# Prompt states of a Mamba-2 scan as three fp32r products, and the decay clamp on ScalarE

## What was changed

The token-major B tile and the two decayed x tiles are rounded to fp32r on ScalarE (`btok_hi`, `xw_hi`) and their rests are made on VectorE (`btok_lo`, `xw_lo`). Each fp32 state product becomes three fp32r products that accumulate in one bank. The clamp moves from VectorE to ScalarE: `min(v - acs, 0)` becomes `Relu(acs - v)`, and the exponential takes a scale of -1. The three exponentials go from t = 24, 25, 27 to t = 25, 26, 27, behind the gate's tanh.

```diff
     xws, _ = sb("xws", [64, 512], F32R, used["xw"][0] + 2 * 2048)
+    xw_lo, _ = sb("xw_lo", [P, 2, 512], F32R, used["xw"][0])
+    btok_lo, _ = sb("btok_lo", [P, 2, NS], F32R, used["btok"][0])
...
+    btok_hi, at = sb("btok_hi", [P, 2, NS], F32R, at)
+    xw_hi = [sb("xw_hi0", [P, 512], F32R, used["offe"][0])[0], sb("xw_hi1", [P, 512], F32R, used["xwe"][0])[0]]
...
                 wait(pool, "h0_product", DB * g)
+                pool.wait_ge(sem("prompt_state"), g + 1)
                 pool.dma_start(xwe[:, :].bitcast(F32), outer_dram.rearrange("t y n -> (t y) n")).then_inc(sem("outer_landed"), 16)
...
             def seg_exp(c, g):
+                t0, n = TOK[c]
+                act.wait_ge(sem("heads_ready"), g + 1)
+                if c == 0:
+                    act.wait_ge(sem("acs_landed"), g * 64 + 64)
+                for j in range(HG):
+                    v = abc[0:n, j, t0:t0 + n]
+                    last = nc.scalar.activation(v, v, ACT.Relu, scale=-1.0, bias=gtv[0:n, ACS + c, j:j + 1])
+                last.then_inc(sem("seg_clamped"), 1)
                 act.wait_ge(sem("seg_clamped"), g * 3 + (c + 1))
-                t0, n = TOK[c]
                 v = abc[0:n, :, t0:t0 + n]
-                nc.scalar.activation(v, v, ACT.Exp).then_inc(sem("seg_exp"), 1)
+                nc.scalar.activation(v, v, ACT.Exp, scale=-1.0).then_inc(sem("seg_exp"), 1)
...
-                        copy(btok[:, 0:2, :], s0[:, 0:256].rearrange("p (c n) -> p c n", c=2))
+                        copy(btok_hi[:, :, :], s0[:, 0:256].rearrange("p (c n) -> p c n", c=2))
...
+                    if t == 3:
+                        act.wait_ge(sem("xw_ready"), g * 3 + 2)
+                        wait(act, "off2_added", g)
+                        wait(act, "h0_product", DB * g)
+                        for c in range(2):
+                            copy(xw_hi[c][:, :], xw[:, c, :]).then_inc(sem("xw_rounded"), 1)
...
-                    if t in (24, 25, 27):
-                        seg_exp((24, 25, 27).index(t), n)
                     if t in (24, 25):
                         z_tanh(t - 24, n, chunk_at(g, 23), par)
+                    if t in (25, 26, 27):
+                        seg_exp(t - 25, n)
...
-            def clamp(c, g):
-
-                t0, n = TOK[c]
-                if c == 0:
-                    dve.wait_ge(sem("acs_landed"), g * 64 + 64)
-                for j in range(HG):
-                    v = abc[0:n, j, t0:t0 + n]
-                    last = ts(v, v, gtv[0:n, ACS + c, j:j + 1], 0.0, ALU.subtract, ALU.min)
-                last.then_inc(sem("seg_clamped"), 1)
-
...
                     if t == 4:
                         dve.wait_ge(sem("btok_ready"), g + 1)
+                        tt(btok_lo[:, :, :], s0[:, 0:256].rearrange("p (c n) -> p c n", c=2), btok_hi[:, :, :].bitcast(F32),
+                           ALU.subtract).then_inc(sem("btok_split"), 1)
+                        for c in range(2):
+                            dve.wait_ge(sem("xw_rounded"), g * 2 + c + 1)
+                            tt(xw_lo[:, c, :], xw[:, c, :], xw_hi[c][:, :].bitcast(F32), ALU.subtract).then_inc(sem("xw_split"), 1)
...
                     if t == 7:
                         dve.wait_ge(sem("x2_turned"), g + 1)
+                        dve.wait_ge(sem("ht_ready"), g + 1)
...
+            def state_product(bank, c):
+
+                mm(bank[:, :], btok_hi[:, c, :], xw_hi[c][:, :], start=True, stop=False)
+                mm(bank[:, :], btok_hi[:, c, :], xw_lo[:, c, :], start=False, stop=False)
+                return mm(bank[:, :], btok_lo[:, c, :], xw_hi[c][:, :], start=False, stop=True)
...
-                        pe.wait_ge(sem("btok_ready"), g + 1)
+                        pe.wait_ge(sem("btok_split"), g + 1)
...
-                        pe.wait_ge(sem("xw_ready"), g * 3 + 2)
-                        mm(s1[:, :], btok[:, 0, :], xw[:, 0, :], **one).then_inc(sem("ht_ready"), 1)
+                        pe.wait_ge(sem("xw_split"), g * 2 + 2)
+                        state_product(s1, 0).then_inc(sem("ht_ready"), 1)
...
-                        mm(s3[:, :], btok[:, 1, :], xw[:, 1, :], **one).then_inc(sem("prompt_state"), 1)
+                        state_product(s3, 1).then_inc(sem("prompt_state"), 1)
```

More of the change, by code:

```diff
@@ L1528, in side_work @@
                         z_silu(t - 25, n, 1 - par, par)
[L1529 to L1536, removed]
+                    if t == 23:
+                        if isinstance(n, int) and n == 0:
+                            dve.wait_ge(sem("dec_ready"), 1)
+                        dve.tensor_copy(gtv[:, :, :], tokv[:, :, ds(n * HG, HG)]).then_inc(sem("heads_ready"), 1)
+                        dve.wait_ge(sem("heads_ready"), n + 1)
             split(1 + LEAD, (1 + LEAD) % 4)
```

## What the kernel has to compute

```python
acs = jnp.cumsum(dt * a.reshape(N_GROUPS, HEADS_PER_GROUP), axis=2)
seg = jnp.exp(jnp.where(causal, acs[:, :, :, None] - acs[:, :, None, :], -jnp.inf))
xdt = x * dt[..., None]
cb = jnp.einsum('bcqgn,bcsgn->bcqsg', cm, bm)
y_diag = jnp.einsum('bcqsgj,bcsgjp->bcqgjp', cb[..., None] * seg, xdt)
decay = jnp.exp(acs[:, :, -1:] - acs)
states = jnp.einsum('bcsgn,bcsgjp->bcgjpn', bm, xdt * decay[..., None])
```

## Baseline

| | before |
|---|---|
| time, median of 3 | 2355.98 us |
| profiled execution, its own time | 2355.64 us |
| its span | 2353.9 us |
| TensorE matmul busy | 2346.1 us (100%), 19158 instructions |
| VectorE busy | 1651.4 us (70%) |
| ScalarE busy | 1060.0 us (45%) |
| granted clock of TensorE | 1.00 |
| from 300 to 400 us | PE 100.00, DVE 87.55, ACT 47.54 us busy |

### Its profile

The page is one execution under the profiler, slowest core; times in us unless marked ns, Lnnn a source line. Parts: engine busy times, 40 slices in busy tenths (PEclk is TensorE's granted clock), DMA queues, the critical chain, the costliest instruction groups (busy, mean ns, idle before and its releaser), DMA issues.

```text
span 2353.9 us, 49580 instructions
## 1 busy us (share of the span) xinstructions
PE 2346.1 (100%) x19158; PEld 2299.7 (98%) x19158; DVE 1651.4 (70%) x3109; ACT 1060.0 (45%) x1583; POOL 109.2 (5%) x202
## 2 busy tenths in 40 slices
PE   9999999999999999999999999999999999999999
PEld 9999999999999999999999999999999999999998
DVE  7798988979888878798956555765555555544444
ACT  6453544535444445646633333554334333333333
POOL 1000000000000002101300000000000000000000
PEclk9999999999999999999999999999999999999999
DMA  7676767677676678566876765555555555555543
GB/s 215 199 225 206 242 189 216 212 214 235 189 225 212 206 239 241 152 194 177 250 204 193 205 211 182 182 171 161 162 169 160 170 162 159 174 197 168 169 159 117
DMA packets 546113, 453.95 MB, mean 193 GB/s; under 512 B 31184, under 2 KB 520112, under 8 KB 545408
## 3 DMA queue, kind: packets, MB, share of 16 engines
q1 hardware_dynamic: 525936, 406.23, 57.4%
q0 software_dynamic: 13392, 34.33, 4.5%
q10 hardware_dynamic: 6624, 11.18, 1.4%
HBM read 412.01 MB, written 38.81 MB: 192 GB/s over the span
## 4 chain that ended last, share of the span: by engine, by line
PE 97%; DVE 2%; issue 0%; ACT 0%; POOL 0%; DVEq 0%; ACTq 0%; POOLq 0%
PE acc L2097 30%; PE acc L2098 29%; PE acc L2099 29%; PE side L2084 1%; PE side L2183 1%; PE side L2235 1%; PE side L2107 0%; DVE cacc L1343 0%; PE side L2400 0%; PE side L2366 0%; PE side L2217 0%; PE acc L2579 0%; PE side L2579 0%; PE side L2577 0%; PE side L2578 0%
## 5 line engine op out<-in xcount | busy, mean ns | idle before, releaser
L1298 DVE TENSOR_TENSOR w_lo<-raw,w_hi 128x1024 fp32r<-128x1024 f32 (+2 forms) x692 | 830.2, 1207 | 513.2 <-ACT w_hi L793 507.7
L793 ACT ACTIVATE w_hi<-raw 128x1024 fp32r<-128x1024 f32 (+2 forms) x692 | 716.6, 1045 | 850.9 <-PE acc L2099 828.4
L2097 PE MATMUL acc<-h_hi,w_hi 128*128 128x288 f32 x3344 | 999.5, 299 | 0.0
L2099 PE MATMUL acc<-h_hi,w_lo 128*128 128x288 f32 x3344 | 986.0, 295 | 0.0
L2098 PE MATMUL acc<-h_lo,w_hi 128*128 128x288 f32 x3344 | 985.2, 295 | 0.0
L2097 PEld LDWEIGHTS acc<-h_hi,w_hi 128*128 128x128 f32 x3344 | 627.8, 188 | 15.5 <-issue 13.3
L2098 PEld LDWEIGHTS acc<-h_lo,w_hi 128*128 128x128 f32 x3344 | 627.4, 188 | 2.2 <-issue 2.2
L2099 PEld LDWEIGHTS acc<-h_hi,w_lo 128*128 128x128 f32 x3344 | 627.8, 188 | 0.0
L2097 PE MATMUL acc<-f_hi,w_hi 128*128 128x288 f32 x698 | 207.0, 296 | 0.0
L2099 PE MATMUL acc<-f_hi,w_lo 128*128 128x288 f32 x698 | 205.7, 295 | 0.0
L2098 PE MATMUL acc<-f_lo,w_hi 128*128 128x288 f32 x698 | 205.4, 294 | 0.0
(11 more groups left out here) (406 smaller groups left out, 2681.1 us busy)
## 6 DMA issues: line engine op xcount, KB each, us to landing
raw<-in_w_in_dram SPq DMA_DIRECT2D x512, 256.0 KB, 3.5
raw<-in_w_ffn_up_dram SPq DMA_DIRECT2D x352, 256.0 KB, 3.4
raw<-in_w_ffn_down_dram SPq DMA_DIRECT2D x160, 256.0 KB, 2.9
raw<-in_w_ssm_out_dram SPq DMA_DIRECT2D x128, 256.0 KB, 3.4
raw<-in_w_glu_dram SPq DMA_DIRECT2D x128, 256.0 KB, 3.7
h<-in_state_ssm_dram SPq DMA_DIRECT2D x32, 512.0 KB, 6.9
out_ssm_sample_dram<-h POOLq DMA_DIRECT2D x32, 512.0 KB, 3.8
raw<-in_w_out_dram SPq DMA_DIRECT2D x64, 256.0 KB, 3.2
```

The source lines that it names most:

```text
L793: copy = lambda out, in_, **k: nc.scalar.activation(out, in_, ACT.Copy, **k)
L1298: tt(w_lo[:, slot, 0:n], raw[:, slot, 0:n], w_hi[:, slot, 0:n].bitcast(F32), ALU.subtract).then_inc(lo_ready, 1)
L2097: mm(o_, wh, xh[:, kt, :], start=first and i == 0, stop=False)
L2099: done = mm(o_, wl, xh[:, kt, :], start=False, stop=last and i == n - 1)
```

## On the chip

Change in run time: +1.0%.

The changed kernel takes 2379.49 us, the median of 4 runs (2378.54 to 2382.06), beside 2356.08 us for the kernel before in the same comparison. The ratio is 1.0102, 95% interval 1.0084 to 1.0119: slower, by 23.4 us, and 9.5 us past the upper end of the forecast range. The profiled run had a span of 2380.3 us and a mean granted clock of TensorE of 0.996; the kernel before had 1.00. The four runs had mean clocks of 0.996, 0.997, 0.998 and 0.998, in the order 2382.06, 2380.15, 2378.84 and 2378.54 us.

The account below looks back on a forecast made before the run. The prediction took TensorE to bound the kernel in the group loop, with no idle time in steady groups. It summed 2356 - 3.6 (products) - 0.9 (first-group wait) + 12 (group-change waits), rounded down to 2362 us, range 2351 to 2370.

Parts of the forecast that it names:

- the mechanism of the wait: Group change: ScalarE's 24 added Relus delay the weight rounding, then VectorE's split and gating, so TensorE waits 1.5 to 2.2 us.
- The term for the waits of TensorE at the group changes: Seven group changes: TensorE waits some 1.5 to 2.2 us at each, 10 to 15 us, entered as +12.
- ScalarE gets later by about 3.1 us, and VectorE's gating behind it: Group end: Relus add about 5.7 us plus 0.3 of waits, 2.9 of idle goes; weight rounding about 3.1 us later.
- The lateness less the slack: Group change: rounding about 3.1 us later, against only 0.9 us between the end of the gatings and TensorE's need.
- the total was rounded down: Final sum: rounded down to 2362 us because a cheaper Relu shrinks the wait quickly.
- The wait of 0.9 us for a gated tile in the first group goes: First group: TensorE's one wait of about 0.9 us should vanish with the clamps gone from VectorE, entered as -0.9.
- The products save 3 to 4 us: State products: three fp32r matmuls take 0.7 us against 0.96, saving 0.2 to 0.27 for each of 16, entered as -3.6.
- The added roundings and splits cost nothing: Around the state products: the added work sits where ScalarE and VectorE both have idle time, at no cost.

## Looking back

### Why the prediction was wrong

The forecast was 2362 us, range 2351 to 2370: slower by 6 us. The direction was right, and so was the mechanism of the wait. The size was not: the kernel got slower by 23.4 us, four times as much. Two steps failed. The term for the waits of TensorE at the group changes was put at 12 us and measured 18.5 us, with 2.2 us more in and after the first group. The lower clock that these waits bring had no term at all; it cost 5.2 us. The waits alone were enough to miss the range: with the clock held up by added matmuls the kernel still took 2374.3 us.

The main cause of the measured outcome: 24 Relus per group on ScalarE, moved there from VectorE, stand ahead of the rounding of a weight chunk and of the last two gate tiles. VectorE gates those tiles late, and TensorE, which had no idle time in a steady group before, waits for them 2.37 to 2.38 us in a typical group change and 3.4 us in the first, on top of which the clock falls behind some of the waits. With only this clamp moved the kernel took 2382.04 us; with only the three fp32r products it took 2353.28 us; with both, 2379.49 us; before, 2356.1 us. With the same Relus, but the last eight of a group issued behind the gate, it took 2358.63 us.

Point by point:

- **ScalarE gets later by about 3.1 us, and VectorE's gating behind it: right, a little low.** The weight rounding and the gate tanh came 3.4 us later against the work before them. The blocks of Relus took 2.45, 2.44 and 1.79 us, 6.7 us a group where 5.7 us was reckoned, and 0.3 us more for waits: 0.295 us a step at 128 columns ((2.45 - 0.387)/7, by the median of one), not 0.25 to 0.28, and 0.21 at 32 columns, not 0.18. The Trainium skill, page "ScalarE: Activation LUTs", section "What ACT_TABLE_LOAD costs", gives 280 ns and 0.833 ns per column for an activation with a bias by partition, with about 93 ns of overlap between two: 387 ns at 128 columns. The trace agrees, with a median of 387 ns.
- **A wait of 1.5 to 2.2 us at each of seven group changes, 10 to 15 us, 12 in the sum: the term was too small.** The lateness less the slack, 3.1 - 0.9 = 2.2 us, was the upper end; the sum took 1.7 us a change without a reason, and the total was rounded down by another 1.5 us. Measured, the lateness was 3.4 us and the slack 0.9. A steady group got 2.65 us longer than with the products alone (103.00 beside 100.35 us), 18.5 us in seven. Of that 2.4 us is idle time by the trace. The rest, about 0.27 us, is overlap that is lost: the last transpose ahead of the wait lasts 0.27 us, and with the products alone the chunk's first matmul starts 0.03 us after its start, in the changed kernel 2.65 us after it.
- **The clock was not in the sum at all: the step that was missing.** In the profiled run, the slowest of the four, at five of the seven waits, late in the wait or within some 1.5 us behind it, the granted clock fell from 1.00 to 0.50 for 3.4 us (6.8 us at one of them), and a 288-column matmul then started every 0.24 us instead of every 0.13. With the wait filled by 2.4 us of matmuls that compute nothing useful, the clock stayed at 1.00 and the kernel took 2374.31 us, 5.2 us less. That is the price of the lower clock between the medians; between the two profiled runs it was 8.5 us (2382.06 beside 2373.57). The Trainium skill, page "TensorE: Matmul & The Clock Gate", section "What's actually happening", says that activity releases a throttle between the two levels, and that the point of the transition varies. The trace agrees on the two levels, 1.00 and 0.50. The same wait of 2.38 us was followed by a fall in some groups and by none in others, which fits a point that varies; what decided it in each group no run here shows.
- **The wait of 0.9 us for a gated tile in the first group goes: right, but others came.** That wait stood ahead of the second group's first weight chunk, and with the clamp on ScalarE it is gone; with the products alone it stays. At the next chunk TensorE then waits 3.4 us, the first of the seven new waits. Two more waits came in the first group, 1.1 us for a masked decay tile and 0.5 us for the B tile's low part. Neither is there with the products alone nor with the clamp alone, so they need both halves of the change; by what path they come is open.
- **The products save 3 to 4 us: right in kind, a little high.** One took 0.79 us where the fp32 one held the engine 0.96; a group got 0.32 us shorter, and the kernel with the products alone was 2.9 us faster, ratio 0.9988 (0.9979 to 0.9998).
- **The added roundings and splits cost nothing: right.** With them and the old clamp TensorE had no new wait. Only together with the moved clamp did the B tile's split cost 0.5 us, once.

The sum as it turned out: 2353.3 with the products alone, 18.5 for seven waits in steady length, 2.2 for the first group and the first change (the first group took 1.1 us more than with the products alone, 80.3 beside 79.2 us from its start to that of the second, and the first change 3.7 us in place of 2.65), 5.2 for the clock: 2379.2 beside 2379.5 measured. The 2.2 us are read from starts in the traces and were not tried alone.

VectorE makes the last two gated tiles behind the split of a weight chunk, and that split waited 2.9 us for ScalarE's rounding. Whether gating first and splitting later would take the wait away was not tried.

### What to carry to other kernels

An engine at 45% of its time can still be the one that everybody waits for: before giving it work, look at its queue ahead of the next result that TensorE needs, also where another engine stands between them, count the slack there (here 0.9 us), and put the new work behind that result. Moving eight small Relus and one exponential behind the gate, with no change in ScalarE's load, won back 20.9 of 23.4 us. Where TensorE is to wait a few microseconds, add a term for the clock that may fall behind it: here 5.2 us on top of about 21 us that the waits cost (2374.3 beside 2353.3 us).

### What the runs showed of the hardware

- One wait of 2.38 us in a group of 103 us, with TensorE busy all the rest of it (3.4 us at the first change), was followed or accompanied by half clock in five of seven cases, and in four of seven with the clamp moved alone. Where 20 passes of 128 columns (2.39 us) took the place of most of each wait, the clock stayed at 1.00 in all groups of the profiled run, though waits of up to 1.2 us were left.
- The waits were equal to 0.01 us at 388, 491, 594, 698 and 804 us of the span, yet the clock stayed up behind the first two and fell at the other three, at two of them before the wait was over. The runs of the changed kernel spread over 3.5 us, and the slower they were the lower was their mean clock (2378.54 us at 0.998, 2382.06 at 0.996).
- A lower clock also came without these waits: of 19 runs of the kernel before, four had a mean clock of 0.998 or 0.999 and took 2357.5 to 2358.2 us, 1.4 to 2.1 us over the median. No trace shows where it fell in them.
- An fp32 product of 128x128 by 128x512 ran as two matmuls and held TensorE for 0.96 us; three fp32r ones took 0.79 us, the later two 0.23 us apart, the first 0.33.
